# A hybrid state-space and attention block on eight cores: a new order of its first part, four-operation complex tables on GpSimd, and the squares of the last two x tiles summed on TensorE

## The chip, the cores and the metric

The kernel runs on all 8 cores of one Trainium2 chip. Each core has the engines TensorE (PE; PEld is its weight load), VectorE (DVE), ScalarE (ACT), GpSimd (POOL) and SyncE (SP, which only issues transfers here). Every core runs the same program for its own block of 128 query tokens, with its own transposed copy of the input; there is no traffic between cores. The metric is the time on the device in microseconds, that of the slowest core.

## The reference

One block of a model with 1,024 tokens and 1,024 features, in float32:

```python
h = rms_norm(x, g_pre_mix);  proj = h @ w_in
u_ssm, qkv_dsa, qkv_fox, f_logit = split(proj)          # 256 | 3*384 | 3*384 | 6 columns
y_ssm = s5_mixer(u_ssm, ...)                            # complex diagonal state space, 16 groups x 64 states
y_dsa = dilated_attention(q, k, v)                      # 6 heads, three (window, dilation) patterns
y_fox = forgetting_attention(q, k, v, log_sigmoid(f_logit + b_f))
mixed = concat(rms_norm(y_ssm), rms_norm(y_dsa), rms_norm(y_fox))   # with gains
x = x + rms_norm(mixed @ w_out)
gate, up = split(rms_norm(x) @ w_gate_up)
x = x + rms_norm((silu(gate) * up) @ w_down)
```

The change is in the first part: the first norm, the projection of `u_ssm`, the query and value projections, and the tables of the state space mixer. `rms_norm` needs, per token, the sum of the squares of x over the features. The mixer's tables are powers of complex numbers: `abar` to the 0th to 7th power (`pwb`), and the turns `e1` (128 positions) and `e8` (96 chunks of 8 positions), each for 8 pairs of groups on 128 partitions.

## The kernel before

All five engines have their instructions in an order written out by hand; they wait for each other with counting semaphores (`wait_ge`, `then_inc`). Each engine works through its own list in order, so a wait holds back everything behind it on that engine. SP's list is the order of the transfers.

Products in float32 are made of three matmuls: each operand is split into a rounded part `_hi` (a copy on ACT) and the rest `_lo` (a subtraction on DVE), and `three` adds hi x hi, lo x hi and hi x lo. So before a tile of x (`xt`, 128 features x 1,024 tokens, 8 tiles numbered k) can be used, ACT must have made `op_hi` (L545) and DVE `op_lo` (L913); the weights `w_u` come in five parts (`uh` L536, `ul`).

The first part, in order of time:

- **x loop** (k = 0 to 7). SP loads x tile by tile (L438 to L444). ACT makes `op_hi` and the square of the tile (L551; tile 0's goes to `rb`, the others alternate between the two halves of `sq`). DVE makes `op_lo` and adds the square to `rb` (`sq_added`). PE multiplies by `uh`/`ul` into PSUM banks 0 to 3 (L1507 to L1513 for tile 0, L1477 to L1479 in `three` for the others). PE begins with `keep_busy` (L1484), matmuls of an identity whose results are not used.
- **Token sums** (`token_sums`, L1499): `rb` holds the squares summed over tiles; eight matmuls with a column of ones sum it over the partitions, between the last matmuls of the x loop.
- **Scale.** DVE reads the sums (`rs`, L932), then splits the second half of the query weights (`qw_lo`); ACT makes Ln and Exp; DVE refines the result to `rn`, and makes `diag`, from which PE makes the broadcast `rb` (L1559).
- **Queries and values.** PE: first half of the queries, the `rb` broadcast, second half of the queries, value tile 0 (`dilated_values(0)`), the 16 transposes of `ud` (L1571), and so on. DVE: `slot_lo` (value weights), `m_re`, `ud` (the projection times the scale), `m_im`, `two`, the low parts of the first values and of the query (`q_lo`, L976). PE waits for `two` and `q_lo` before the transposes of L1588, which are followed by those of `mt` (L1593, copied out by ACT to `mb`, L633), of `uot` and the mixer's input matmuls (L1614, `xp_mm`).
- **Tables.** POOL makes `pwb` and `bbar` (`bb_set`), `e8` up to 64 columns (`e8_done`), the first four columns of `e1`, and from these and `e8` the rest of `e1` (`e1_done`). Every complex product is six operations (`cmul`, or the body of `table`). DVE makes the last 32 columns of `e8` after `mb_mm`, just before the first `turned_back`, the first of a row of elementwise products and scans that lead to `hs`. POOL and DVE lines all show as L1326 and L858, the helpers.

Behind this come the keys, the scores, the two attentions, the output projection and the feed-forward layer, which stream weight panels of 512 KB.

SBUF is laid out in regions that several tensors use at different times: `bbt` and `kf` share `gate_region`.

Of the kernel before, what the change touches and what calls it, by code (L numbers as in the profile page):

```python
# [108 lines left out]
S5_POOL = before(bb_set=1, e8_done=1, e1_done=1)  # L109
# [6 lines left out]
def block_kernel(nc, x_t, x_own, valid, lnc_dram, gains, ffn_gains, gain_rows, w_u, w_q, w_vd, w_vf, w_k, w_panels,  # L116
# [5 lines left out]
    with ctx:  # L122
# [5 lines left out]
        def sem_list(name, n):  # L128
# [7 lines left out]
            ("x_in", KT + 1), ("uf_in", len(U_PARTS)), ("k_in", 2), ("fb_in", 2), ("panel_in", len(RAW_SLOTS))))  # L136
# [100 lines left out]
        rI = region("gate_region", 2 * KB, [("bbt", [P, 2, 2, P], f32)], [("kf", [P, HALF], f32)])  # L237
# [18 lines left out]
        bbt, kf = rI["bbt"], rI["kf"]  # L256
# [38 lines left out]
        def input_parts(k):  # L295

            return [half(0), half(1)] if k == 0 else [slice(0, SEQ)]
# [134 lines left out]
        def _(sync):  # L432
# [89 lines left out]
        def _(act):  # L522
# [33 lines left out]

            act.wait_ge(rb_step, 1)
# [71 lines left out]
            act.wait_ge(s5_pe, S5_PE["bbt_mm"] + 1)  # L629
            act.activation(bbt[:].rearrange("p r n s -> p (r n) s"), quarters(7), ACT.Copy).then_inc(s5_act, 1)  # L630
# [217 lines left out]
        def _(dve):  # L848
# [61 lines left out]
            for k in range(KT):  # L910
                for cols in input_parts(k):
                    dve.wait_ge(x_high, k + 1 + (k > 0 or cols.start > 0))
# [36 lines left out]
            shape = (P, NJ, TS, CH)  # L949
            a_re, a_im = (pwb[:, r].rearrange("p l j -> p j l").unsqueeze(3).to_broadcast(shape) for r in range(2))  # L950
            b_re, b_im = (bbar[:, r].unsqueeze(2).to_broadcast(shape) for r in range(2))
            m_re, m_im = (mt[:, r].rearrange("p j (s c) -> p j s c", s=TS) for r in range(2))
            u1, u2 = (mb[:, r].rearrange("p j (s c) -> p j s c", s=TS) for r in range(2))
            dve.wait_ge(s5_pool, S5_POOL["bb_set"] + 1)
            tt(u1, a_re, b_re, ALU.mult)
            link(tt(u2, a_im, b_im, ALU.mult))
            link(tt(m_re, u1, u2, ALU.subtract))

# [20 lines left out]


# [44 lines left out]
            dve.wait_ge(s5_pe, S5_PE["mb_mm"] + 4)  # L1025
            rest = NC - ST
            w_re, w_im = (wp[:, r, 9, :].unsqueeze(2).to_broadcast((P, NJ, rest)) for r in range(2))
            tt(e8[:, 0, :, ST:NC], e8[:, 0, :, 0:rest], w_re, ALU.mult)
            tt(hs[:, 0, :, 0:rest], e8[:, 1, :, 0:rest], w_im, ALU.mult)
            tt(e8[:, 1, :, ST:NC], e8[:, 0, :, 0:rest], w_im, ALU.mult)  # L1030
            link(tt(hs[:, 1, :, 0:rest], e8[:, 1, :, 0:rest], w_re, ALU.mult))
# [960 lines left out]
```

## Time and profile before

| | us |
|---|---|
| median of 3 runs | 376.31 (375.39 to 377.78) |
| the profiled execution | 375.67 |
| its span on the slowest core (core 5) | 373.9 |
| spans of the eight cores | 370.7 to 373.9 |
| PE busy in the span | 349.0 (93%) |
| DVE / ACT / POOL busy | 265.7 (71%) / 196.4 (53%) / 109.3 (29%) |

The profile is of one execution. A row of a timeline gives the start in us from the beginning of the span, the duration, the engine, the line, the operation with output and inputs, and the count of merged instructions; in square brackets stands the idle time of the engine before it, and what ended it. A float32 matmul of 128 or fewer columns shows as two records here (`x10` for five). The times of single matmuls overlap, so the distance between starts is what one costs. A row of the stretches gives the busy time of each engine, then the granted clock of PE as a share of 2.4 GHz, the mean busy share of the 16 DMA engines, and GB/s.

### The profile page before, as it was taken

Reading aid. Unit: us, or ns where it says so; the run is one execution under the profiler, and the core shown is the slowest. Engines: PE = TensorE matmul, PEld = TensorE weight load, DVE = VectorE, ACT = ScalarE, POOL = GpSimd, SP = SyncE. Lnnn points to the kernel's source line nnn. Section 1 sums busy time; section 2 is a strip of 40 time slices with the busy share of each in tenths; the row PEclk is TensorE's granted clock in tenths of the full one; section 3 lists DMA queues with packets and bytes.
Section 4 is the critical chain, followed back from the end, with each engine's and each line's share of the span. In section 5 each row is a group of like instructions: output and inputs, shape, how many; then the busy total and the mean of one; then the engine's idle time right before and its main releaser. Section 6 shows DMA issues by size and latency. Waiting matters only on the chain.

```text
span 373.9 us, 5086 instructions; the slowest of 8 cores (370.7 to 373.9 us)
## 1 busy us (share of the span) xinstructions
PE 349.0 (93%) x1878; PEld 301.7 (81%) x1878; DVE 265.7 (71%) x376; ACT 196.4 (53%) x320; POOL 109.3 (29%) x148
## 2 busy tenths in 40 slices
PE   6699779999979999999999999997999999999993
PEld 5478679999859979878999987785788888888882
DVE  3698896999998448754411135778999877777873
ACT  4887636312025744544311134778897666666642
POOL 5899999990258301354000010000000000000000
PEclk9989998999999799999999999999888888888999
DMA  5996300004312501661100199388999999998001
GB/s 91 297 316 229 113 3 0 2 2 151 134 41 73 168 0 20 209 226 58 57 2 0 32 306 344 114 251 263 305 353 331 351 309 329 336 349 301 3 1 56
DMA packets 18989, 60.98 MB, mean 163 GB/s; under 512 B 2312, under 2 KB 4616, under 8 KB 18964
## 3 DMA queue, kind: packets, MB, share of 16 engines
q1 hardware_dynamic: 18964, 60.66, 50.3%
q8 instruction: 15, 0.25, 0.3%
q14 instruction: 10, 0.08, 0.1%
HBM read 60.10 MB, written 0.55 MB: 162 GB/s over the span
## 4 chain that ended last, share of the span: by engine, by line
PE 72%; DVE 19%; issue 3%; DMA 3%; ACT 2%; SPq 1%; DVEq 0%; ACTq 0%
PE ps L1477 21%; PE ps L1478 20%; PE ps L1479 20%; DVE tm L858 4%; DMA xt<-x_t 3%; PE ps L1701 2%; PE ps L1688 2%; DVE zz L1010 2%; DVE hs L858 2%; DVE zz L858 1%; DVE slot_lo L858 1%; DVE e L858 1%; ACT slot_hi L679 1%; PE ps L1876 1%; DVE mb L858 1%
## 5 line engine op out<-in xcount | busy, mean ns | idle before, releaser
L1477 PE MATMUL ps<-slot_hi,op_hi 128*128 128x384 f32 (+1 forms) x120 | 41.9, 349 | 0.0
L1326 POOL TENSOR_TENSOR k_lo<-kf,k_hi 128x512 fp32r<-128x512 f32 (+2 forms) x11 | 16.8, 1530 | 85.4 <-ACT k_hi L604 85.4
L1478 PE MATMUL ps<-slot_lo,op_hi 128*128 128x384 f32 (+1 forms) x120 | 41.1, 342 | 0.0
L1479 PE MATMUL ps<-slot_hi,op_lo 128*128 128x384 f32 (+1 forms) x120 | 40.8, 340 | 0.0
L1477 PE MATMUL ps<-op_hi,kw_hi 128*128 128x512 f32 (+2 forms) x96 | 36.4, 379 | 1.8 <-DVE kf L858 1.7
L1478 PE MATMUL ps<-op_lo,kw_hi 128*128 128x512 f32 (+2 forms) x96 | 35.2, 366 | 0.0
L1479 PE MATMUL ps<-op_hi,kw_lo 128*128 128x512 f32 (+2 forms) x96 | 35.2, 366 | 0.0
L969 DVE SCALAR_TENSOR_TENSOR vs<-ps,rn,vs 128x384 fp32r<-128x384 f32 x14 | 8.6, 617 | 28.3 <-ACT vs L580 28.0
L604 ACT ACTIVATE k_hi<-kf 128x512 fp32r<-128x512 f32 (+2 forms) x12 | 6.7, 561 | 36.0 <-DVE kf L858 36.0
L858 DVE TENSOR_TENSOR split_a<-panel_raw,split_a 128x1024 fp32r<-128x1024 f32 x21 | 24.9, 1217 | 1.0 <-ACT split_a L703 1.0
L1477 PEld LDWEIGHTS ps<-slot_hi,op_hi 128*128 128x128 f32 x120 | 22.9, 191 | 0.3 <-issue 0.2
L1478 PEld LDWEIGHTS ps<-slot_lo,op_hi 128*128 128x128 f32 x120 | 23.0, 191 | 0.0
L1479 PEld LDWEIGHTS ps<-slot_hi,op_lo 128*128 128x128 f32 x120 | 22.9, 190 | 0.0
L1477 PEld LDWEIGHTS ps<-op_hi,kw_hi 128*128 128x128 f32 x96 | 18.9, 197 | 4.6 <-issue 1.9
L580 ACT ACTIVATE vs<-ps,rn 128x384 fp32r<-128x384 f32 x14 | 8.1, 579 | 26.7 <-PE ps L1479 26.7
L703 ACT ACTIVATE split_a<-panel_raw 128x1024 fp32r<-128x1024 f32 x21 | 21.4, 1053 | 0.0
L1479 PEld LDWEIGHTS ps<-op_hi,kw_lo 128*128 128x128 f32 x96 | 18.8, 196 | 2.5
L1478 PEld LDWEIGHTS ps<-op_lo,kw_hi 128*128 128x128 f32 x96 | 18.9, 197 | 2.1
L831 ACT ACTIVATE hid_hi_t<-ps 128x256 fp32r<-128x256 f32 x11 | 4.2, 385 | 30.0 <-PE ps L1876 30.0
L858 DVE TENSOR_TENSOR pt<-ps,pt 128x512 fp32r<-128x512 f32 (+1 forms) x24 | 14.3, 619 | 8.0 <-ACT pt L664 7.8
L1477 PE MATMUL ps<-split_a,h_hi 128*128 128x512 f32 x44 | 19.0, 432 | 0.0
L1479 PE MATMUL ps<-split_a,h_lo 128*128 128x512 f32 x44 | 18.9, 430 | 0.0
(343 smaller groups left out, 1004.7 us busy)
## 6 DMA issues: line engine op xcount, KB each, us to landing
panel_raw<-w_panels SPq DMA_DIRECT2D x30, 512.0 KB, 9.4
more<-w_panels SPq DMA_DIRECT2D x14, 512.0 KB, 12.1
raw_d<-w_panels SPq DMA_DIRECT2D x14, 512.0 KB, 12.0
xt<-x_t SPq DMA_DIRECT2D x7, 512.0 KB, 12.1
raw_m<-w_panels SPq DMA_DIRECT2D x7, 512.0 KB, 11.2
kw_raw<-w_k SPq DMA_DIRECT2D x6, 512.0 KB, 4.2
fb<-cum_scratch SPq DMA_DIRECT2D x6, 512.0 KB, 6.7
raw_h<-w_panels SPq DMA_DIRECT2D x5, 512.0 KB, 12.2
```

The costliest lines, as they stand in the source:

```text
L580: act.activation(vs[:, m, :, 0:DH], ps[:, bank, 0:ATT_W].rearrange("p (h d) -> p h d", d=DH), ACT.Copy, scale=rn[:, m:m + 1]).then_inc(v_h ...
L604: act.activation(k_hi[:, n % 2, cols], kf[:, 0:cols.stop - cols.start], ACT.Copy).then_inc(k_high, 1)
L703: act.activation(panel(i)[0], raw(i), ACT.Copy).then_inc(panel_high, 1)
L858: return dve.tensor_tensor(out, a, b, op)
L969: dve.scalar_tensor_tensor(out=vs[:, m, :, DH:2 * DH], in0=ps[:, bank, 0:ATT_W].rearrange("p (h d) -> p h d", d=DH), scalar=rn[:, m:m + 1] ...
L1010: return dve.tensor_tensor_scan(out=row, data0=decay[:].rearrange("p j c -> p (j c)"), data1=row, initial=0.0, op0=ALU.mult, op1=ALU.add)
L1326: return pool.tensor_tensor(out, a, b, op)
L1477: pe.matmul(out, w_hi, x_hi, start=first, stop=False)
L1478: pe.matmul(out, w_hi, x_lo, start=False, stop=False)
L1479: return pe.matmul(out, w_lo, x_hi, start=False, stop=last)
L1688: last = pe.transpose(ps[:, 4 + b, tok(m % 4)], pr[:, tok(m)], ident[:])
L1701: last = pe.matmul(ps[:, 6, 0:2 * P], vs[:, m, u % NH, :], pt[:, m].rearrange("p a n -> p (a n)"), start=m == seen_tiles(u, 0).start, stop ...
```

## The change

- **Tile 1 in halves.** x tile 1, like tile 0, is loaded, split and multiplied in two halves of 512 tokens. The weights' splits `u_high` and `u_low` come ahead of the wait for the x tile that needs them.
- **PE's order within a tile**: all hi x hi, then lo x hi, then hi x lo, with a wait for each operand of its own, instead of one wait for `op_lo` ahead of `three`. Six `keep_busy` matmuls stand behind tile 0.
- **Squares of tiles 6 and 7** stay in the two halves of `sq`; DVE doesn't add them. `token_sums` sums three parts for each of the 8 token tiles, in one block ahead of the last two matmuls of the x loop.
- **Order behind it.** PE: both halves of the queries, then the `rb` broadcast, then value tile 0 in two halves. ACT: first half of the value weights ahead of Ln. DVE: `ud` ahead of `m_re`.
- **Tables.** `times` makes a complex product in four operations, two of them on the real and imaginary part together, with `far_tmp` (in `gate_region`) as its scratch; `e8` is made by POOL up to 96 columns, and DVE's part of it is gone. ACT's copy to `bbt` waits until the first columns of `e1` are there (`e1_near`).

```diff
+        rI = region("gate_region", 2 * KB, [("bbt", [P, 2, 2, P], f32)], [("kf", [P, HALF], f32)],
+                    [("far_tmp", [P, 2, NJ, NC - ST], f32)])
...
-            return [half(0), half(1)] if k == 0 else [slice(0, SEQ)]
+            return [half(0), half(1)] if k < 2 else [slice(0, SEQ)]
+        ADDED = KT - 2
+        def inputs_by(k, h):
+            return 2 * k + h + 1 if k < 2 else k + 3
... SP
+                if k == 1:
+                    for h in range(2):
+                        sync.dma_start(xt[:, 1, half(h)], x_t[:, 1, half(h)]).then_inc(x_in[KT + 1 if h else 1], 16)
+                    continue
... ACT
             for k in range(KT):
+                if k and U_PARTS[u_part(k)].start == k:
+                    u_high(u_part(k))
                 act.wait_ge(x_in[k], 16)
...
+            def value_weights_high(h):
+                act.wait_ge((slot_in, slot_late_in)[h], 16)
+                act.activation(slot_hi[:, KH[h], :], slot_raw[:, KH[h], :], ACT.Copy).then_inc(w_high, 1)
+            value_weights_high(0)
             act.wait_ge(rb_step, 1)
             act.activation(rs[:, 1, :], rs[:, 0, :], ACT.Ln).then_inc(ln_done, 1)
...
+            value_weights_high(1)
...
             act.wait_ge(s5_pe, S5_PE["bbt_mm"] + 1)
+            act.wait_ge(s5_pool, S5_POOL["e1_near"] + 1)
             act.activation(bbt[:].rearrange("p r n s -> p (r n) s"), quarters(7), ACT.Copy).then_inc(s5_act, 1)
... DVE
-                if k:
+                if 0 < k < ADDED:
                     dve.wait_ge(sq_done, k + 1)
...
+            (ud, value_low and query_low stand here now, ahead of m_re)
             tt(u1, a_re, b_re, ALU.mult)
             link(tt(u2, a_im, b_im, ALU.mult))
             link(tt(m_re, u1, u2, ALU.subtract))
-            (ud, value_low and query_low stood here)
...
-            dve.wait_ge(s5_pe, S5_PE["mb_mm"] + 4)
-            rest = NC - ST
-            tt(e8[:, 0, :, ST:NC], e8[:, 0, :, 0:rest], w_re, ALU.mult)
-            (five more operations)
             dve.wait_ge(s5_pe, S5_PE["xp_mm"] + 1)
             turned_back(prefix_inputs(0), prefix_inputs(1), e8, NC, zz8)
... POOL
-            def cmul(o_re, o_im, a_re, a_im, b_re, b_im, t1, t2):
-                tt(t1, a_re, b_re, ALU.mult)
-                (five more operations)
+            def times(out, a, b_re, b_im, t):
+                tt(out, a, b_re, ALU.mult)
+                link(tt(t, a, b_im, ALU.mult))
+                tt(out[:, 0], out[:, 0], t[:, 1], ALU.subtract)
+                link(tt(out[:, 1], out[:, 1], t[:, 0], ALU.add))
... in table
+                while have < n:
+                    new = min(have, n - have)
+                    w_re, w_im = (wp[:, r, b, :].unsqueeze(1).unsqueeze(3).to_broadcast((P, 2, NJ, new)) for r in range(2))
+                    times(e[:, :, :, have:have + new], e[:, :, :, 0:new], w_re, w_im, far_tmp[:, :, :, 0:new])
+                    have, b = have + new, b + 1
-            table(e8, 3, ST)
+            table(e8, 3, NC)
             pool.sem_inc(s5_pool, 1)
             table(e1, 1, near)
+            pool.sem_inc(s5_pool, 1)
... PE
+            def token_sums():
+                pe.wait_ge(sq_added, ADDED - 1)
+                pe.wait_ge(sq_done, KT)
+                for m in range(NT):
+                    parts = [rb[:, tok(m)], sq[:, 0, tok(m)], sq[:, 1, tok(m)]]
+                    for i, part in enumerate(parts):
+                        last = pe.matmul(ps[:, 4, m:m + 1], part, ones_f[:, 0:1], start=i == 0, stop=i == 2)
+                last.then_inc(sq_mm, 1)
...
+            for k in range(KT):
+                for sides in ([0], [1]) if k < 2 else (range(2),):
+                    (wait uf_high, x_high)   projected(uh, op_hi, k, sides, first=k == 0)
+                    (wait uf_split)          projected(ul, op_hi, k, sides)
+                    (wait x_split)
+                    if k == KT - 1:
+                        projected(uh, op_lo, k, [0], last=True)
+                        token_sums()
+                        projected(uh, op_lo, k, [1], last=True).then_inc(u_mm, 1)
+                    else:
+                        projected(uh, op_lo, k, sides)
+                if k == 0:
+                    keep_busy(6)
...
             queries(qw_hi, qw_lo, range(KT // 2))
+            pe.wait_ge(w_split, 2)
+            queries(qw_hi, qw_lo, range(KT // 2, KT))
             pe.wait_ge(diag_done, 1)
             (the rb broadcast)
-            pe.wait_ge(w_split, 2)
-            queries(qw_hi, qw_lo, range(KT // 2, KT))
-            dilated_values(0)
+            dilated_values(0, range(KT // 2))
+            dilated_values(0, range(KT // 2, KT))
```

Words in round brackets on a line of the diff sum up lines that are left out or moved.

## Rows read from the trace of the kernel before

**Rows 1.** The page: busy time, share of the span and instructions of each engine

```profile
PE 349.0 (93%) x1878; PEld 301.7 (81%) x1878; DVE 265.7 (71%) x376; ACT 196.4 (53%) x320; POOL 109.3 (29%) x148
```

**Rows 2.** Timeline of PE, the x loop and the token sums

```profile
8.12 1.38 PE L1484 MATMUL ps<-ident 128*128 128x128 f32 x10 [0.58 <-DMA u_raw<-w_u]
...
15.98 0.50 PE L1477 MATMUL ps<-op_hi,uh 128*128 128x512 f32 x1 [2.59 <-DVE ul L858]
...
24.39 0.39 PE L1479 MATMUL ps<-op_hi,ul 128*128 128x512 f32 x1
...
35.59 0.39 PE L1479 MATMUL ps<-op_hi,ul 128*128 128x512 f32 x1
35.81 0.72 PE L1499 MATMUL ps<-ones_f,rb 128*128 128x1 f32 x6
36.40 0.48 PE L1477 MATMUL ps<-op_hi,uh 128*128 128x512 f32 x1
```

**Rows 3.** Timeline of PE, from the broadcast to the keys

```profile
43.18 1.98 PE L1559 MATMUL ps<-diag,ones_f 128*128 128x512 f32 x4 [1.91 <-DVE diag L858]
...
53.68 2.53 PE L1571 MATMUL ps<-ident,ud 128*96 128x128 f32 x16 [2.13 <-DVE ud L858]
...
63.05 0.60 PE L1588 MATMUL ps<-ident,two 128*128 128x128 f32 x4
...
111.18 0.44 PE L1477 MATMUL ps<-op_hi,kw_hi 128*128 128x448 f32 x1 [1.70 <-DVE kf L858]
```

**Rows 4.** Stretches: busy time, then granted clock, DMA share, GB/s

```profile
18.00:20.00 2.00, 2.00 (x6) 1.61 (x5) 2.00 (x3) 2.00 (x3) 1.92 (x3) 0.50 0.97 348
...
40.00:50.00 10.00, 8.09 (x41) 6.78 (x40) 9.83 (x11) 7.76 (x12) 9.76 (x9) 1.00 0.31 107
50.00:60.00 10.00, 7.87 (x46) 7.50 (x45) 9.80 (x12) 3.42 (x11) 9.45 (x16) 0.83 0.01 2
```

**Rows 5.** Timeline of DVE, from the sums to the keys

```profile
39.09 0.17 DVE L932 TENSOR_SCALAR rs<-ps 128x8 f32<-128x8 f32 x1 [3.12 <-PE ps L1499]
...
46.85 2.76 DVE L858 TENSOR_TENSOR mb<-pwb,bbar 128x1024 f32<-128x1024 f32 x2
...
51.05 2.48 DVE L858 TENSOR_TENSOR ud<-ps,rb 128x640 f32<-128x640 f32 x4
...
58.95 0.56 DVE L976 SCALAR_TENSOR_TENSOR q_lo<-ps,q_hi 128x384 fp32r<-128x384 f32 x1
...
65.50 0.47 DVE L858 TENSOR_TENSOR e<-e,wp 128x256 f32<-128x256 f32 x1 [0.86 <-PE ps L1593]
65.89 1.07 DVE L858 TENSOR_TENSOR hs<-e,wp 128x256 f32<-128x256 f32 x1
...
71.31 1.82 DVE L858 TENSOR_TENSOR tm<-ps,e 128x768 f32<-128x768 f32 x2
...
110.41 0.62 DVE L858 TENSOR_TENSOR kf<-ps,rb 128x448 f32<-128x448 f32 x1 [0.21 <-DVE hs L858]
```

**Rows 6.** Timeline of ACT, tiles 1 and 4 of x, and `bbt`

```profile
13.08 1.15 ACT L545 ACTIVATE op_hi<-xt,g_sb 128x1024 fp32r<-128x1024 f32 x1 [1.27 <-DMA xt<-x_t]
...
21.47 1.15 ACT L545 ACTIVATE op_hi<-xt,g_sb 128x1024 fp32r<-128x1024 f32 x1 [1.45 <-DMA xt<-x_t]
...
63.88 0.60 ACT L630 ACTIVATE bbt<-ps 128x512 f32<-128x512 f32 x1
```

**Rows 7.** Value weights: issue on SP; size and median us to landing

```profile
22.37 1.53 SPq L452 DMA_DIRECT2D slot_raw<-w_vd x2
...
slot_raw<-w_vd SPq DMA_DIRECT2D x2, 780.0 KB, 13.1
```

**Rows 8.** Timeline of POOL: start of `e8`, one step of it, `e1` behind its near part

```profile
28.04 0.11 POOL L1399 MEMSET e<- 128x8 f32 x1 [0.16 <-POOL bbar L1326]
...
43.35 1.94 POOL L1326 TENSOR_TENSOR ya<-e,wp 128x128 f32<-128x128 f32 x1
...
64.04 0.84 POOL L1326 TENSOR_TENSOR e<-e 128x384 f32<-128x384 f32 x1
```

More of the change, by code:

```diff
@@ L108 @@
 S5_DVE = before(ud_done=2, mt_done=1, xp_used=1, start_done=1, xo_used=1, h_done=1, y5_sum=1, glu_sum=1, y5_gated=1, y5_scaled=1)
-S5_POOL = before(bb_set=1, e8_done=1, e1_done=1)
+S5_POOL = before(bb_set=1, e8_done=1, e1_near=1, e1_done=1)
 NORMS = before(ssm=1, dsa=1, fox=1, z=2, x2=2, o=2)
@@ L255, in block_kernel @@
             rH[n] for n in ("sp", "pwb", "ang", "kr", "wp", "bbar", "scr", "wg", "row"))
-        bbt, kf = rI["bbt"], rI["kf"]
+        bbt, kf, far_tmp = rI["bbt"], rI["kf"], rI["far_tmp"]
         more = sb("more", [P, 3, D])
@@ L947, in _ @@
                    ALU.subtract).then_inc(w_split, 1)
[L949 to L957, printed above, removed]
             dve.wait_ge(rb_done, 1)
@@ L978, in query_low @@
                                          op1=ALU.subtract).then_inc(q_split, 1)
+            shape = (P, NJ, TS, CH)
+            a_re, a_im = (pwb[:, r].rearrange("p l j -> p j l").unsqueeze(3).to_broadcast(shape) for r in range(2))
+            b_re, b_im = (bbar[:, r].unsqueeze(2).to_broadcast(shape) for r in range(2))
+            m_re, m_im = (mt[:, r].rearrange("p j (s c) -> p j s c", s=TS) for r in range(2))
+            u1, u2 = (mb[:, r].rearrange("p j (s c) -> p j s c", s=TS) for r in range(2))
+            dve.wait_ge(s5_pool, S5_POOL["bb_set"] + 1)
+            tt(u1, a_re, b_re, ALU.mult)
+            link(tt(u2, a_im, b_im, ALU.mult))
+            link(tt(m_re, u1, u2, ALU.subtract))
             tt(u1, a_re, b_im, ALU.mult)
@@ L1386, in abar_powers @@
                     then = slice(TS - 1 - n - new, TS - 1 - n)
-                    a_re, a_im = (pwb[:, r, first, :] for r in range(2))
-                    b_re, b_im = (pwb[:, r, TS - 1 - n:TS - n, :].to_broadcast((P, new, NJ)) for r in range(2))
-                    cmul(pwb[:, 0, then, :], pwb[:, 1, then, :], a_re, a_im, b_re, b_im, scr[:, 0, 0:new, :], scr[:, 1, 0:new, :])
+                    b_re, b_im = (pwb[:, r, TS - 1 - n, :].unsqueeze(1).unsqueeze(1).to_broadcast((P, 2, new, NJ)) for r in range(2))
+                    times(pwb[:, :, then, :], pwb[:, :, first, :], b_re, b_im, scr[:, :, 0:new, :])
                     n += new
@@ L1514, in _ @@
-            for k in range(1, KT):
-                pe.wait_ge(uf_split, u_part(k) + 1)
-                pe.wait_ge(x_split, k + 2)
-                for h in range(2):
-                    for n in range(2):
-                        if k == KT - 1 and h == 1:
-                            token_sums(range(3) if n == 0 else range(3, 6))
-                        last = three(ps[:, 2 * n + h, :], uh[:, k, tok(n)], ul[:, k, tok(n)], op_hi[:, k, half(h)],
-                                     op_lo[:, k, half(h)], False, k == KT - 1)
@@ new lines, in projected @@
+            def projected(w, x, k, sides, first=False, last=False):
+                for h in sides:
+                    for n in range(2):
+                        ins = pe.matmul(ps[:, 2 * n + h, :], w[:, k, tok(n)], x[:, k, half(h)], start=first, stop=last)
+                return ins
+            for k in range(KT):
+                for sides in ([0], [1]) if k < 2 else (range(2),):
+                    pe.wait_ge(uf_high, u_part(k) + 1)
+                    pe.wait_ge(x_high, inputs_by(k, sides[-1]))
+                    projected(uh, op_hi, k, sides, first=k == 0)
+                    pe.wait_ge(uf_split, u_part(k) + 1)
+                    projected(ul, op_hi, k, sides)
+                    pe.wait_ge(x_split, inputs_by(k, sides[-1]))
+                    if k == KT - 1:
[6 more added lines that the diff above has]
+                    keep_busy(6)
```

73 lines of the change are left out of this document (10 added, 63 removed).

## Prediction

> **What bounds the kernel now.** I read the busy shares first: TensorE (PE) is busy 93% of the span, no other compute engine over 71% [rows 1]. What shortens the program is therefore idle PE time, PE work at the low clock, or a chain of another engine that PE waits for. PE's own timeline shows where that is in the part touched. PE stops 2.59 us before the matmuls of x tile 1 [rows 2], 1.91 us for `diag`, 2.13 us for `ud`, and 1.70 us for a key evacuation at 111 us [rows 3]. After the first stop the granted clock is 0.50 (1.2 GHz instead of 2.4) [rows 4]. The price of that: from 24.39 to 35.59 there are 48 matmuls in 11.20 us, 0.233 us each; the 29 from 15.98 to 24.39 take 8.41 us, and 29 x 0.233 = 6.77, so 1.64 us were lost [rows 2].
>
> Then VectorE's (DVE's) timeline [rows 5]. From 39.09 us, when the sums of squares are read, it is one nearly unbroken chain: the scale, `diag`, the splits of the value weights, `m_re` from 46.85, `ud` from 51.05, `q_lo` at 58.95, the tail of `e8` from 65.50, the first `turned_back` from 71.31, and the key evacuation of 110.41 for which PE stands waiting. So there are two paths to follow up to 111 us: PE's order and DVE's chain. Behind 111 us PE is the limit and has little idle time, so I let what is gained by then reach the end unchanged.
>
> **The sums of squares: 0.6 us earlier.** PE's six new `keep_busy` matmuls stand behind tile 0. Five of them are ten records lasting 1.38 us [rows 2]; six are about 1.5. Tile 0 ends near 13.2 (the stop before 15.98 began there), so tile 1 can start at 14.7, against 15.98. Its inputs are there: `op_hi` of tile 1 started at 13.08, when its transfer landed [rows 6]; a half is no later, and `u_high` and `ul` now come ahead of the wait for x. The extra SP issue is of the kind of which two take 1.53 us [rows 7], but the DMA engines are 97% busy then [rows 4]: bytes bound arrival, not issues, and I add nothing (at most 0.8 for later tiles). With no stop the clock should hold. The next late arrival is tile 4: its `op_hi` starts at 21.47 [rows 6], done about 22.5; PE wants it at 14.7 + 36 x 0.233 = 23.1. On DVE the additions of tiles 6 and 7 go, so tile 7's `op_lo` is ready near 31, before PE's 31.5.
>
> Against this stand the sums. Six token records take 36.40 - 35.81 = 0.59 us, 0.098 each [rows 2]. Before there are 16, now three parts x 8 tiles x 2 = 48: 4.7 us instead of 1.6, and nothing hides them. Two matmuls now stand behind the sums, so 82 are ahead: 14.7 + 82 x 0.233 + 4.7 = 38.5, against 39.09. Bounds: 1.0 later than before if the clock falls all the same (1.64), 0.7 earlier than 38.5 if tile 1 has less to wait for.
>
> **The new order behind the sums.** On ACT the first half of the value weights is now split ahead of Ln. Behind that wait stand Ln, Exp and with them the whole scale. Its two transfers are issued from 22.37 on, and 13.1 us is the middle time to landing [rows 7]: the first half is there about 35.5, plus 1.5 for the copy, 37.0. That is 1.5 us before 38.5, so it costs nothing; a later landing would cost one for one. PE does the second half of the queries before the `rb` broadcast, beside DVE's `qw_lo`, scale and `diag`, so the 1.91 us are filled. DVE does `ud` before `m_re`: the 4.2 us from 46.85 to 51.05 move behind it, and `ud` is done about 10.4 us after the sums are read, just when PE has finished the first value tile. The 2.13 us go too.
>
> But DVE still does the same work up to `q_lo`, 58.95 + 0.56 - 39.09 = 20.4 us [rows 5], and PE needs `q_lo` at L1588. Before, PE came there at 63.05 [rows 3], 24.0 after the sums, when DVE was long ready. Less the two stops and one stretch of low clock (0.83 over 50 to 60 us [rows 4], priced at 1.64 as above) PE comes 18.3 after them, and has a **new wait of about 2.2 us**: L1588 starts at 38.5 + 20.4 + 0.1 = 59.0. The gain there is 4.05, of which 0.6 is the term above and 3.45 the order.
>
> **From there along DVE's chain.** L1588 to `turned_back` is PE work and ACT copies, 71.31 - 63.05 = 8.26 us. The tail of `e8` on DVE, 5.8 us from 65.50, ends at the same moment, so its removal alone gives nothing there; it leaves DVE idle for about 5 us. `turned_back` starts at 67.3, and the 4.05 stands. From 71.31 to 110.41 DVE takes 39.1 us. GpSimd (POOL) runs beside the first part of it, and that stretches DVE: one 256-element operation takes 0.47, the next of the same shape 1.07 [rows 5], 0.6 more. With POOL mostly done by then, I take off half of three such delays, 0.9 (bounds 0 and 1.8).
>
> Two terms go the other way. Half clock followed the stop before tile 1 and the one before `ud`, but not the one before the `rb` broadcast (1.00 over 40 to 50 us) [rows 4]. The new wait is of that length: 0.7, somewhat under half of 1.64 (0 to 1.64). And POOL's operations get longer, so a DVE operation can stand behind a longer one: half of one such delay, 0.3 (0 to 1.8).
>
> Sum: -0.6 - 3.45 - 0.9 + 0.7 + 0.3 = **-3.9 us**. PE doesn't take it back: L1588 to 111.18 was 48.1 us, 1.70 of it waiting [rows 3], so it comes to the keys at 59.0 + 46.4 + 0.7 = 106.1, and DVE's evacuation is at 106.5. The profiled execution took 375.67 us (span 373.9 and 1.8 around it), so 371.8; the median of the runs shown is 0.64 above it, and I forecast **372.4**.
>
> **POOL, at no cost as long as it is early.** `times` replaces six operations by four, two of them of double size, and `e8` now runs to 96 columns. `bbt` on ACT now waits for `e1_near`, because `far_tmp` lies in its memory; queued behind it on ACT are the `mb` and `uot` copies, for which PE waits. `bbt` started at 63.88 [rows 6], 0.83 after L1588; it is wanted at 59.8 now. Before, the near part of `e1` was ready at 64.04 [rows 8]. 384 elements take 0.84 us there, while 128 took 1.94 in DVE's chain [rows 8]: what POOL pays is per collision more than per element. By count: 54 `tensor_tensor` from 28.04 to 64.04 are 0.67 us each, 36 are 24 us; the eight operations fewer ahead of the tables start them about 4.5 us earlier: 23.5 + 24 = 47.5. By elements: 23.5 + 36.0 + 3.4 for 1,536 more = 62.9. I take 53, nearer the count: 6.8 us of cover, and 3.1 us late at the far end.
>
> The Trainium skill (SBUF — State Buffer, Who interferes with whom) says that a VectorE instruction with two SBUF inputs contends with a GpSimd instruction that reads SBUF. The trace agrees (1.07 against 0.47 us). By that rule the longer GpSimd operations speak against this change, and the term of 0.3 could be its upper bound, which would give 373.9.
>
> **Rivals.**
> 1. *The new wait on `e1_near` decides (slower).* If merging saves POOL nothing and its start doesn't move, `e1_near` comes at 64.04 + 3.4 = 67.4, 7.6 behind 59.8: 372.4 + 7.6 = 380.0. The whole gain is gone from 63.7 on. For it: 64.04 is late already by this measure. Against it: 26 operations fewer on POOL up to there. Chance 0.07.
> 2. *The new wait brings the low clock, or POOL's longer operations hold DVE.* 1.64 instead of 0.7 gives 373.3, 1.8 instead of 0.3 gives 373.9, both 374.8. For it: rows 4 and 5; against: the clock didn't fall after each stop, and DVE has 5 us to spare behind `q_lo`. Chance 0.22.
> 3. *The first part gains nothing.* The low clock comes anyway near 17 us and the sums cost 3.1 more: they are read at 40.1, so 374.0. For it: the sums' price [rows 2]; against: no stop remains. Chance 0.13.
> 4. *More than forecast:* the clock holds, nothing holds DVE, all the relief comes, tile 1 is earlier: 372.4 - 0.7 - 0.3 - 0.9 - 0.7 = 369.8. Chance 0.10.
>
> **How the numbers follow.** The forecast has the remaining 0.48: 372.4, its own range 371.0 to 373.3. One per cent is 3.76 us, about what a measurement of this kernel can tell from no change; faster by that means below 372.5. There lie some 0.36 of the forecast, rival 4's 0.10 and a little of rival 3: 0.47. Slower (above 380.1) is half of rival 1 and a little for a wait I don't see: 0.05. Within 1% is the rest, 0.48. The range takes in rivals 2, 3 and 4 and ends short of rival 1: 369.6 to 376.0.
>
> **What would show it.** Right: no stop before tile 1 and full clock to 36 us; 48 token records in 4.7 us; sums read near 38.5; no wait before the `rb` broadcast or `ud`; a wait of about 2 us at L1588's work; `turned_back` near 67; `e1_near` near 53. Wrong: a `bbt` long after that wait, half clock from 17 to 21 us, Ln held back by the weights, or PE waits behind 111 us that grow by what was gained.

## The result, and the profile after

The changed kernel takes 383.56 us (median of all 6 runs, 381.93 to 394.56) where the kernel before takes 376.42 us beside it: a ratio of 1.0163, 95% interval 1.0115 to 1.0212, where 372.4 us was forecast. In some executions of either kernel the cores of a die run slower at a lower clock; ratios here, and the times of the experiments, come from the other executions alone. The profiled execution of after took 381.93 us (slowest core 6, span 380.1), 6.26 more than that of before (375.67).

The page's busy times, columns as in [rows 1]:

```profile
PE 358.5 (94%) x1922; PEld 311.7 (82%) x1922; DVE 262.0 (69%) x369; ACT 196.8 (52%) x321; POOL 101.0 (27%) x122
```

DVE has 3.7 us less to do, POOL 8.3 less, PE 9.5 more. So DVE and POOL have less work than before and the kernel is slower all the same; where PE's extra time lies has to be looked for. PE's timeline on core 6, which answers to [rows 2, 3] (L1492 is now the token sums, L1554 the `rb` broadcast, L1565 the `ud` transposes, L1582 those of `two`, which were L1588):

```profile
11.41 1.50 PE L1475 MATMUL ps<-ident 128*128 128x128 f32 x12
12.66 0.71 PE L1499 MATMUL ps<-op_hi,uh 128*128 128x512 f32 x2
...
34.07 0.31 PE L1492 MATMUL ps<-ones_f,rb 128*128 128x1 f32 x2
34.24 0.68 PE L1492 MATMUL ps<-ones_f,sq 128*128 128x1 f32 x4
...
40.66 0.99 PE L1492 MATMUL ps<-ones_f,sq 128*128 128x1 f32 x4
41.52 1.20 PE L1499 MATMUL ps<-op_lo,uh 128*128 128x512 f32 x2
...
47.83 1.88 PE L1554 MATMUL ps<-diag,ones_f 128*128 128x512 f32 x4
53.84 1.91 PE L1565 MATMUL ps<-ident,ud 128*96 128x128 f32 x16
...
66.66 1.09 PE L1582 MATMUL ps<-ident,two 128*128 128x128 f32 x4 [4.80 <-DVE q_lo L980]
67.53 3.62 PE L1587 MATMUL ps<-ident,mt 128*128 128x128 f32 x16
```

Three of the four stops of before are gone (no bracket at 12.66, 47.83 and 53.84). In their place stand token sums of 7.45 us (34.07 to 41.52) and one stop of 4.80 us. The granted clock of the same core, stretches as in [rows 4]:

```profile
20.00:36.00 16.00, 16.00 (x71) 13.64 (x69) 11.96 (x10) 13.37 (x13) 14.98 (x25) 0.81 0.73 240
36.00:40.00 4.00, 4.00 (x27) 4.00 (x28) 0.00 (x0) 0.00 (x0) 3.77 (x7) 0.70 0.00 0
40.00:44.00 4.00, 4.00 (x15) 3.81 (x16) 2.31 (x3) 2.08 (x5) 3.92 (x4) 0.50 0.00 0
...
68.00:72.00 4.00, 4.00 (x20) 4.00 (x19) 2.58 (x3) 2.77 (x5) 3.92 (x4) 0.50 0.00 0
```

It falls to 0.50 (1.2 GHz) while PE does nothing but token sums, with no stop at all ahead, and again behind the stop for `q_lo`. VectorE's timeline answers to [rows 5], ScalarE's `bbt` to [rows 6], GpSimd's `e1` operations to [rows 8]:

```profile
41.69 0.17 DVE L946 TENSOR_SCALAR rs<-ps 128x8 f32<-128x8 f32 x1 [8.82 <-PE ps L1492]
...
51.01 2.47 DVE L872 TENSOR_TENSOR ud<-ps,rb 128x640 f32<-128x640 f32 x4
53.40 3.65 DVE L872 TENSOR_TENSOR mb<-pwb,bbar 128x1024 f32<-128x1024 f32 x2
57.09 1.75 DVE L872 TENSOR_TENSOR mt<-mb 128x1024 f32<-128x1024 f32 x1
58.87 3.89 DVE L872 TENSOR_TENSOR mb<-pwb,bbar 128x1024 f32<-128x1024 f32 x2
...
65.97 0.54 DVE L980 SCALAR_TENSOR_TENSOR q_lo<-ps,q_hi 128x384 fp32r<-128x384 f32 x1
...
77.67 1.82 DVE L872 TENSOR_TENSOR tm<-ps,e 128x768 f32<-128x768 f32 x2 [7.09 <-PE ps L1608]
...
116.56 0.62 DVE L872 TENSOR_TENSOR kf<-ps,rb 128x448 f32<-128x448 f32 x1 [0.21 <-PE ps L1470]
...
67.78 0.60 ACT L644 ACTIVATE bbt<-ps 128x512 f32<-128x512 f32 x1 [5.15 <-PE ps L1582]
...
52.55 0.84 POOL L1330 TENSOR_TENSOR e<-e 128x384 f32<-128x384 f32 x1 [0.18 <-POOL e L1330]
...
54.15 1.82 POOL L1330 TENSOR_TENSOR e<-e 128x384 f32<-128x384 f32 x1
...
59.66 2.02 POOL L1330 TENSOR_TENSOR e<-e,turn_tmp 128x384 f32<-128x384 f32 x1
```

The place of the loss can be read as a ledger, each term a difference of rows (the slowest core of each, core 6 after, core 5 before):

| step | forecast | measured | from |
|---|---|---|---|
| sums read | -0.6 | +2.6 | 41.69 against 39.09 |
| from there to `two` on PE | -3.45 | +1.0 | 66.66 - 41.69 = 25.0 against 63.05 - 39.09 = 24.0 |
| from `two` to the first `turned_back` | +0.7 | +2.75 | 77.67 - 66.66 = 11.0 against 8.26 |
| from there to the key evacuation that PE waits for | -0.9 + 0.3 | -0.2 | 116.56 - 77.67 = 38.9 against 110.41 - 71.31 = 39.1 |
| sum | -3.9 | +6.15 | the executions differ by 6.26 |

Core 5 of before came late to `two` (63.05, where the median of its eight cores is 61.5), so the second term looks small here. Between the medians of the eight cores the sums come 1.8 us later, `two` 4.9 and the first `turned_back` 6.3: there the stretch from the sums to `two` costs most.

Behind that key evacuation nothing is lost or won (263.5 us to the end of the span in both). One core of the same execution goes another way. Core 4, span 370.7 against 377 to 380 on the others, VectorE and then GpSimd:

```profile
38.12 0.17 DVE L946 TENSOR_SCALAR rs<-ps 128x8 f32<-128x8 f32 x1 [5.25 <-PE ps L1492]
...
51.93 2.36 DVE L872 TENSOR_TENSOR mb<-pwb,bbar 128x1024 f32<-128x1024 f32 x2
54.32 1.23 DVE L872 TENSOR_TENSOR mt<-mb 128x1024 f32<-128x1024 f32 x1
...
69.65 1.82 DVE L872 TENSOR_TENSOR tm<-ps,e 128x768 f32<-128x768 f32 x2 [4.54 <-PE ps L1608]
...
58.23 1.69 POOL L1330 TENSOR_TENSOR e<-e 128x384 f32<-128x384 f32 x1 [0.18 <-POOL e L1330]
```

There the sums are read 3.6 us earlier and GpSimd's 384-element operations begin 5.7 us later, when VectorE is through with most of `mb` and `mt`: 1.2 us for each of these 1024-element operations instead of 1.75 to 1.95. The first `turned_back` comes 8.0 us earlier.

### The profile page after: what moved, and what is told of

Its sections match the earlier page's. It is cut to its first block, busy times and chain, and to the rows that moved or that the text cites. A ratio compares the mean times of both kernels' runs of the same rounds, so it can differ in the third digit from the quotient of the medians.

```text
span 380.1 us, 5142 instructions; the slowest of 8 cores (370.7 to 380.1 us)
## 1 busy us (share of the span) xinstructions
PE 358.5 (94%) x1922; PEld 311.7 (82%) x1922; DVE 262.0 (69%) x369; ACT 196.8 (52%) x321; POOL 101.0 (27%) x122
## 4 chain that ended last, share of the span: by engine, by line
PE 75%; DVE 19%; issue 3%; ACT 2%; POOL 0%; DVEq 0%; POOLq 0%; ACTq 0%
PE ps L1468 19%; PE ps L1469 18%; PE ps L1470 18%; PE ps L1499 6%; PE ps L1695 2%; PE ps L1682 2%; DVE tm L872 2%; DVE mb L872 2%; PE ps L1492 2%; PE ps L1475 2%; DVE split_a L872 2%; DVE split_c L872 1%; DVE hs L872 1%; DVE zz L1024 1%; DVE slot_lo L872 1%
## 5 line engine op out<-in xcount | busy, mean ns | idle before, releaser
L872 DVE TENSOR_TENSOR split_a<-panel_raw,split_a 128x1024 fp32r<-128x1024 f32 x21 | 24.9, 1219 | 1.0 <-ACT split_a L717 1.0
L1468 PEld LDWEIGHTS ps<-slot_hi,op_hi 128*128 128x128 f32 x120 | 22.9, 191 | 0.9 <-DVE slot_lo L872 0.5
L593 ACT ACTIVATE vs<-ps,rn 128x384 fp32r<-128x384 f32 x14 | 8.1, 578 | 26.7 <-PE ps L1470 26.7
L717 ACT ACTIVATE split_a<-panel_raw 128x1024 fp32r<-128x1024 f32 x21 | 21.4, 1052 | 0.0
L669 ACT ACTIVATE pr<-ps,nm 128x704 f32<-128x704 f32 (+1 forms) x12 | 11.8, 982 | 15.6 <-DVE nm L1091 15.6
L1468 PE MATMUL ps<-split_a,h_hi 128*128 128x512 f32 x44 | 19.1, 434 | 0.0
## 6 DMA issues: line engine op xcount, KB each, us to landing
raw_d<-w_panels SPq DMA_DIRECT2D x14, 512.0 KB, 11.4
xt<-x_t SPq DMA_DIRECT2D x6, 512.0 KB, 10.1
```

The source lines that it names most:

```text
L593: act.activation(vs[:, m, :, 0:DH], ps[:, bank, 0:ATT_W].rearrange("p (h d) -> p h d", d=DH), ACT.Copy, scale=rn[:, m:m + 1]).then_inc(v_h ...
L669: act.activation(pr[:, cols], two_banks(SCORE_BANK[u])[:, at], ACT.Exp, scale=-1.0, bias=nm[:, u:u + 1], accum_out=den[:, u:u + 1]).then_i ...
L717: act.activation(panel(i)[0], raw(i), ACT.Copy).then_inc(panel_high, 1)
L872: return dve.tensor_tensor(out, a, b, op)
L1468: pe.matmul(out, w_hi, x_hi, start=first, stop=False)
```

## The experiments

Theory A: GpSimd's tables, earlier now, put their long operations beside VectorE's chain, `q_lo` is late and PE stands waiting for it. Theory B: the 48 token sums, 7.45 us, are the loss. Theory C: the price is the wait for `q_lo` and the half clock behind it. Theory D: it is the clock of 0.81 in the x loop on two cores (6 and 7; from 20 to 36 us the kernel before had 0.85 and 0.87 on the same two). All runs below were on chips on which the kernel before is faster than beside the result, and each ratio is to the kernel before on the same chip. It takes 367.6 us (hold_far, dve_adds, hold_adds, tables6), 367.3 (after_again, before_tables, order_only, quiet_fill) or 367.7 (before_sq, after_fill, quiet2, quiet_fill2). Where no interval is given, the time rests on one execution (after_again: two).

| kernel | time, us | ratio to before | sums read | from there to the end of `q_lo` | `q_lo` ends |
|---|---|---|---|---|---|
| after again | 373.18, 376.62 | 1.016, 1.026 | 37.8 to 41.9 | 25.0 to 25.8, two cores 22.7, 22.9 | 66.1 to 67.0, two cores 60.5, 61.3 |
| hold_far | 367.24 | 1.0015 (0.9979 to 1.0050) | 38.3 to 41.6 | 20.8 to 22.4 | 60.6 to 62.5 |
| dve_adds | 366.15 | 0.9968 (0.9944 to 0.9991) | 34.3 to 37.5 | 23.0 to 24.4 | 58.1 to 60.6 |
| hold_adds | 366.40 | 0.9974 (0.9953 to 0.9995) | 34.4 to 37.4 | 23.0 to 23.3 | 57.4 to 60.6 |
| tables6 | 366.36 | 0.997 | 36.8 to 40.4 | 20.2 to 21.4 | 58.2 to 61.1 |
| order_only | 365.87 | 0.996 | 34.1 to 38.8 | 19.0 to 21.6 | 53.1 to 59.2 |
| before_tables | 369.82 | 1.007 | 37.9 to 39.7 | 23.8 to 25.4 | 62.0 to 64.8 |
| before_sq | 369.81 | 1.0067 (1.0047 to 1.0087) | 43.2 to 44.9 | 20.4 to 21.3 | 64.2 to 65.6 |
| after_fill | 369.91 | 1.006 | 38.4 to 41.6 | 24.9 to 26.7, one core 22.7 | 65.5 to 66.5, one core 61.1 |
| quiet2 | 366.36 | 0.9960 (0.9929 to 0.9992) | 34.2 to 37.3 | 19.8 to 23.1 | 54.0 to 59.1 |
| quiet_fill2 | 364.72 | 0.9920 (0.9901 to 0.9939) | 34.1 to 36.3 | 18.9 to 20.6 | 53.9 to 55.2 |

The last three columns are of the profiled execution, over its cores, from VectorE's timeline (`rs` and `q_lo`); before had 38.3 to 40.8, 20.1 to 20.7 and 58.7 to 61.5 in the one execution of it that was traced, that of [rows 5].

**The control: after_again, the changed kernel on another chip.**

> The changed kernel itself, beside the experiments, since the first four kernels ran on a chip on which the kernel before takes 367.6 us and TensorE has the full clock through the x loop, which it had not where the change was timed first. Theory A (VectorE beside POOL's long operations, then the wait of TensorE for q_lo and the half clock behind it): the loss is there on this chip too, q_lo ends at 65 to 66.5 us on most cores, ratio 1.013 to 1.018. Theory D (the 0.81 clock of the x loop on the other chip made the loss): ratio 0.998 to 1.006. If A holds, the kernel with the table e1 held, at 1.0015, has taken back 4 to 6 us.

The lower of its two times is 5.9 us over the kernel before, at a granted clock of 1.00 from 24 to 32 us on all cores. Theory D falls: the loss is the same without the 0.81. Two cores (spans 363.6 and 363.1, the rest 369.3 to 371.4) escape it in the way of core 4 above.

**hold_far: GpSimd's far part of `e1` waits for `mt`.**

```
             pool.wait_ge(q_mm, 1)
+            pool.wait_ge(s5_dve, S5_DVE["mt_done"] + 1)
```

> The changed kernel, but POOL waits with the far part of the table e1 (the 384-element operations, 1.8 to 2.0 us each beside VectorE) until VectorE is through with mt. Nothing is left out. Theory A (these operations beside VectorE's mb and mt made each of VectorE's 1024-element operations 1.75 to 1.95 us instead of 1.2 to 1.4): mb and mt fall back to 1.2 to 1.4 us each, the stretch from the read sums to the end of q_lo from 24.8 to about 20.5 us, the wait of TensorE for q_lo from 4.7 to about 1 us, and the time from about 383 to about 378 us (ratio to before 1.004). Theory B (the token sums are what is late) and theory D (the low clock in the x loop): the sums are read as late as in the changed kernel and the end moves by less than 1 us, ratio 1.013 to 1.018. A third way: the table e1 ends so late (about 82 us instead of 74.5) that VectorE's second turning back waits for it and the gain comes back as that wait.

VectorE on core 3, and the first held operation of GpSimd:

```profile
53.11 2.35 DVE L872 TENSOR_TENSOR mb<-pwb,bbar 128x1024 f32<-128x1024 f32 x2
55.49 1.23 DVE L872 TENSOR_TENSOR mt<-mb 128x1024 f32<-128x1024 f32 x1
...
70.26 1.82 DVE L872 TENSOR_TENSOR tm<-ps,e 128x768 f32<-128x768 f32 x2 [5.00 <-PE ps L1609]
...
60.98 0.84 POOL L1330 TENSOR_TENSOR e<-e 128x384 f32<-128x384 f32 x1 [8.41 <-DVE two L999]
```

One wait on an engine that has time takes back the whole loss, though the sums are read as late as ever. A holds: the six operations of `mb` and `mt` cost 7.2 us on every core instead of 10.7 to 11.05, PE's wait falls to 0.2 to 0.6, from `two` to the first `turned_back` it takes 8.3 us again on every core, and `e1` is not late for the second turning back.

**dve_adds: the squares added on VectorE again, 16 token sums.**

```
-        ADDED = KT - 2
+        ADDED = KT
...
-                    parts = [rb[:, tok(m)], sq[:, 0, tok(m)], sq[:, 1, tok(m)]]
-                    for i, part in enumerate(parts):
-                        last = pe.matmul(ps[:, 4, m:m + 1], part, ones_f[:, 0:1], start=i == 0, stop=i == 2)
+                    last = pe.matmul(ps[:, 4, m:m + 1], rb[:, tok(m)], ones_f[:, 0:1], start=True, stop=True)
```

> The changed kernel, but the squares of the last two x tiles are added on VectorE again and the token sums are 16 one-column products instead of 48. Nothing is left out. Theory B (the 48 products, 7.5 us on the slowest core, and the clock that falls during them are the loss): the sums are read about 2 us earlier than in the changed kernel (about 39.5 instead of 41.7), and the time falls by about 2 us, to ratio 1.010. Theory A alone (the loss is VectorE beside POOL, later): the two additions of about 1.1 us each on VectorE eat what the products gave, and the time stays within 1 us, ratio 1.014 to 1.019.

PE, then VectorE and GpSimd on core 0:

```profile
35.40 1.84 PE L1490 MATMUL ps<-ones_f,rb 128*128 128x1 f32 x16
37.11 0.71 PE L1497 MATMUL ps<-op_lo,uh 128*128 128x512 f32 x2
...
37.28 0.17 DVE L946 TENSOR_SCALAR rs<-ps 128x8 f32<-128x8 f32 x1 [0.57 <-PE ps L1490]
...
53.55 3.64 DVE L872 TENSOR_TENSOR mb<-pwb,bbar 128x1024 f32<-128x1024 f32 x2
...
52.40 2.03 POOL L1330 TENSOR_TENSOR far_tmp<-e,wp 128x512 f32<-128x512 f32 x1
```

B holds too, and by more than expected: the 16 products take 1.71 us (37.11 - 35.40), VectorE's two additions fill time in which it waited for the sums (8.82 us on core 6 of the changed kernel, 0.57 on core 0 here), and `q_lo` ends 6 to 8 us earlier. A isn't gone: GpSimd's 512-element steps of `e8` now stand beside `mb` and `mt`, which take 10.4 to 11.1 us as before. That is why **hold_adds**, both edits, adds nothing:

> Both edits together: POOL's far part of e1 held until mt is done, and the squares added on VectorE with 16 token sums. If A and B both hold and add up: sums read at about 39.5, q_lo done at about 60, time about 376 us, ratio 0.998 to 1.000. If only A holds: as the kernel with the held table alone, ratio about 1.004. If neither: 1.013 or more.

The wait holds the far part of `e1`, and that was no longer beside the chain; `mb` and `mt` take 10.4 to 11.1 us as without it.

**One part alone: tables6 (the new order and 48 sums, the old tables), order_only (the new order; old tables, 16 sums), before_tables (the old kernel with the new tables), before_sq (the old kernel with 48 sums).** Their edits are the parts of the change's diff undone or applied: `times` against `cmul` with the tail of `e8`, and `ADDED` with `token_sums`.

> The changed kernel's order of the first part and its token sums on TensorE, but with the tables as they were: six operations a step, e8 up to 64 columns on POOL, its tail on VectorE. Nothing is left out. Theory A (the new tables put POOL's long operations beside VectorE's chain): POOL's long operations come later again, mb and mt take 1.2 to 1.5 us each, the time is about 378 us, ratio 1.003 to 1.006, in spite of the tail of e8 being back on VectorE. If the new order itself or the token sums make the loss: 382 us or more, ratio 1.014 or more.

> The changed kernel's order of the first part alone: tables of six operations as before, the squares added on VectorE, 16 token sums. Theory A: without the new tables and without the 48 products the order is a gain: sums read at 36 to 37.5 us, q_lo at 57 to 58.5, ratio 0.990 to 0.995. Rival: TensorE waits for q_lo behind its shorter queue and loses the clock there, as it does in the kernel with VectorE's additions (q_lo 58 to 60, first turning back at 69 to 70 all the same): ratio 0.996 to 1.000.

> The kernel before with the new tables alone (four operations a step, e8 whole on POOL, its tail gone from VectorE, the wait of bbt for e1's near part); the old order and the old token sums stay. Theory A: POOL's 384-element operations come earlier and stand beside VectorE's mb and mt, which take 1.5 to 1.9 us each instead of 1.4, q_lo 2 to 4 us later, ratio 1.003 to 1.010. What the forecast had assumed (VectorE's chain keeps its length, its relief of 3.6 us behind kw_lo is worth 0.9): ratio 0.996 to 0.999.

> The kernel before with one part of the change alone: the squares of the last two x tiles are not added on VectorE, the token sums are 48 one-column products instead of 16, in the places of the old order. Theory B (48 products are paid on TensorE's path: 16 of them took 2.2 us before, 48 take 6.5 us at the full clock in the changed kernel): the sums are read 2 to 3 us later, ratio 1.003 to 1.008. What the forecast had assumed (the products take the place of VectorE's last two additions, sums read as early or 0.6 us earlier): ratio 0.997 to 1.001.

Of before_tables, VectorE and GpSimd on core 1; of before_sq, VectorE and the granted clock on core 5, in this order:

```profile
48.37 4.06 DVE L860 TENSOR_TENSOR mb<-pwb,bbar 128x1024 f32<-128x1024 f32 x2
...
49.31 2.03 POOL L1318 TENSOR_TENSOR far_tmp<-e,wp 128x512 f32<-128x512 f32 x1
```

```profile
43.61 0.17 DVE L934 TENSOR_SCALAR rs<-ps 128x8 f32<-128x8 f32 x1 [10.16 <-PE ps L1504]
...
38.00:42.00 4.00, 4.00 (x26) 3.71 (x25) 0.00 (x0) 0.00 (x0) 3.77 (x10) 0.73 0.00 0
42.00:46.00 4.00, 4.00 (x16) 4.00 (x16) 2.36 (x4) 2.16 (x4) 3.84 (x7) 0.50 0.72 262
```

In the old order the tables alone cost 2.6 us (369.82 - 367.25) and the 48 sums alone 2.1 (369.81 - 367.67). The forecast had the tables as a gain of 0.6 (-0.9 + 0.3) and the additional products as a cost of 3.1. In before_sq the sums were read 4.9 us later than in the trace of [rows 5] (medians of the cores), where theory B expected 2 to 3. In the new order either of them alone costs under 1 us against order_only, and both together 7.

That is less sure for tables6: four of its five executions had one core at 370.6 to 372.9 us, at a clock of 0.963 to 0.975 like its fellows, and 366.36 is the one without. hold_far had such a core in two of nine executions (370.1 and 367.8), dve_adds and order_only had none. No trace of such a core is on record, and the reason stays open.

The table above fits what the traced executions took: against order_only (`q_lo` done at 55.0, median of the cores) the tables make it 4.3 us later by a longer chain (dve_adds, 59.3), the 48 sums 5.3 later by a later start (tables6, 60.3), and both together 11.4 (66.4). In these four kernels something else covers it up to about 60 us, and what lies beyond is paid.

In order_only what covers it is GpSimd. The order alone gains 1.4 us, not 3.45. That lies in the range that its expectation gave to the rival (0.996 to 1.000), but it came another way: PE's wait for `q_lo` is only 0.5 to 2.0 us. The order brings the first `turned_back` to 63.3 to 65.1 us on seven of eight cores, where tables6 has 66.6 to 70.8, yet the first score maximum comes at 109.1 to 111.6, no earlier than in tables6 (109.3 to 110.9). VectorE of order_only on core 2:

```profile
63.34 1.82 DVE L871 TENSOR_TENSOR tm<-ps,e 128x768 f32<-128x768 f32 x2
...
75.04 0.91 DVE L871 TENSOR_TENSOR tm<-zz,e 128x8 f32<-128x8 f32 x2
75.98 0.76 DVE L871 TENSOR_TENSOR scr<-tm 128x8 f32<-128x8 f32 x1
...
83.30 2.36 DVE L871 TENSOR_TENSOR tm<-ps,e 128x1024 f32<-128x1024 f32 x2 [0.66 <-POOLq L1455]
...
107.69 0.62 DVE L871 TENSOR_TENSOR kf<-ps,rb 128x448 f32<-128x448 f32 x1 [0.21 <-DVE hs L871]
```

The chain of 8-element operations from 75.04 takes 6.8 us to the end of `start` at 81.9, beside GpSimd's `e1`; in hold_far, with GpSimd done (core 0), it takes 2.1 us (81.92 to 84.05). Then VectorE waits for the end of `e1`, 0.48 to 0.66 us on seven of eight cores. From the first `turned_back` to the key evacuation that PE waits for it is 44.35 us on this core (107.69 - 63.34), against 39.1 in [rows 5]. So most of what the order wins is lost again there.

**after_fill: 12 products ahead of the wait for `q_lo`.**

```
+            dilated_values(2, range(KT // 2))
             pe.wait_ge(s5_dve, S5_DVE["mt_done"] + 1)
             pe.wait_ge(q_split, 1)
```

(The other half of this value tile takes the old place of this one, behind the `bbt` transposes.)

> The changed kernel, but the first half of the third value tile (12 products, about 2.1 us at the full clock) stands ahead of TensorE's wait for q_lo, and its second half behind the bbt transposes. Theory C (the 4.2 to 4.8 us for which TensorE stands still, and the half clock behind it, are the price of the late q_lo): the wait falls to about 2.3 us, the clock behind it is less low, and the time falls by 2 to 3.5 us, from 1.016 to 1.007 to 1.011. If the path runs through VectorE after q_lo and not through TensorE: within 0.5 us of the changed kernel, ratio 1.014 to 1.018.

PE on core 0, and the granted clock there:

```profile
65.87 0.63 PE L1583 MATMUL ps<-ident,two 128*128 128x128 f32 x4 [2.53 <-DVE q_lo L980]
66.33 1.91 PE L1588 MATMUL ps<-ident,mt 128*128 128x128 f32 x16
...
68.00:72.00 4.00, 4.00 (x42) 3.79 (x42) 1.62 (x2) 2.33 (x8) 3.84 (x5) 1.00 0.01 4
```

The wait is about 2 us shorter, and on this core the clock doesn't fall behind it: the `mt` transposes take 1.91 us instead of 3.62. From 68 to 72 us it is 1.00 on five cores; on the others (2, 5 and 6) it is 0.65 to 0.82, and they are the three longest (366.8 to 368.1, the rest 361.4 to 365.8). The time is 3.3 us under after_again's lower one, so C holds for a good half of the loss, by one execution of each. What is left of the wait stays, since `q_lo` is as late as in the changed kernel.

**quiet_fill and quiet2: a version that beats both.** VectorE's additions, the fill, `e1`'s near part ahead of `e8`, and the long steps of `e8` behind `mt` (with their temporaries in the idle tile `more`, so `bbt` waits for nothing):

```
+                    if have == NC - ST:
+                        pool.wait_ge(s5_dve, S5_DVE["mt_done"] + 1)
...
-            table(e8, 3, NC)
-            pool.sem_inc(s5_pool, 1)
             table(e1, 1, near)
+            table(e8, 3, NC)
             pool.sem_inc(s5_pool, 1)
```

> The changed kernel with the squares added on VectorE, and with POOL's tables arranged so that its long operations keep out of VectorE's chain: e1's near part first, then e8 up to 32 columns, then a wait for mt, then the two last steps of e8 (512 elements an operation) and the far part of e1 (temporaries in a tile that is idle then, so bbt waits for nothing); and the first half of the third value tile stands ahead of TensorE's wait for q_lo, in place of behind the bbt transposes. Theory A: mb and mt at 1.2 us each, slot_lo at 1.8, q_lo done at 56 to 58 us, TensorE's wait for it under 2 us, first turning back at 65 to 66, ratio 0.984 to 0.990. If the clock falls all the same behind a short wait: 0.992 to 0.997. If POOL's e8 then comes too late for the first turning back: VectorE waits for POOL there, and the ratio is 0.997 to 1.003.

> The kernel with VectorE's additions, the fill and both long steps of e8 behind mt once more, for an interval. Its undisturbed cores took 360 to 362.5 us where those of the kernel before took 362.5 to 365: ratio 0.992 to 0.996. It beats the kernel before if the interval ends below 1; if the undisturbed cores misled, 0.998 to 1.002.

The first of these gave no time to compare; the second gives 0.9920 (0.9901 to 0.9939). What each of its parts gives was not tried. VectorE on core 0, the held step of GpSimd, and PE at `two`:

```profile
49.98 2.36 DVE L871 TENSOR_TENSOR mb<-pwb,bbar 128x1024 f32<-128x1024 f32 x2
...
54.21 1.05 POOL L1329 TENSOR_TENSOR e<-e,wp 128x512 f32<-128x512 f32 x1 [5.35 <-DVE two L998]
...
56.55 0.60 PE L1582 MATMUL ps<-ident,two 128*128 128x128 f32 x4
```

No wait is left at `two`, and `q_lo` ends earlier than the 56 to 58 us that were expected. The expected 0.984 to 0.990 didn't come all the same: as with the order alone, the stretch behind the first `turned_back` became longer. To the first key evacuation it takes 28.6 us (median of the cores), 30.2 in order_only and 25.7 in before. In **quiet2** only the last step of `e8` waits (`have == ST`), so that GpSimd ends earlier:

> The kernel with VectorE's additions, the fill and POOL's long operations behind mt, but only the last step of e8 (64 to 96 columns) waits for mt; the step from 32 to 64 runs as soon as it can. In the kernel with both steps held, TensorE had 1.5 us in hand at q_lo, and VectorE's second turning back waited for POOL's e1 until 82.3 us. If POOL's end is what the turning back waits for: e1 is done about 5 us earlier, q_lo about 2 us later, and the undisturbed cores' spans fall from 361.5 to about 359.5 us, ratio 0.987 to 0.991. If VectorE's loss beside the 512-element operations eats it: 361 to 362 us, ratio 0.993 to 0.996.

Its median is above that of quiet_fill2 (366.36 and 364.72), but the intervals overlap. `mb` and `mt` take 8.0 to 10.1 us, against 7.2 to 8.3. The expected 2 us didn't come, and that VectorE pays for what GpSimd wins is likely, not shown.

## Why the prediction was wrong, by its steps

- **No stop before tile 1:** right, and twelve `keep_busy` records took 1.50 us as forecast. That the token sums began at 34.07, against 33.8 (14.7 + 82 x 0.233), is luck: on core 6 tile 1 began at 12.66, 2 us earlier than forecast, and the 82 matmuls took 21.4 us instead of 19.1, at a clock of 0.81 from 20 us on.
- **"48 token records in 4.7 us", and with them "the sums 0.6 us earlier": failed.** They took 7.45 us on core 6, and the sums were read at 38.1 to 41.7 over the cores, against 38.5. At the full clock six take 0.67 us behind the first six (core 2 of after_again), against 0.59 [rows 2]: 5.3 us for the 48 by that, which is near the forecast, and less than the 6.5 from which before_sq's expectation started. But while they ran the clock fell to 0.50, and six took 1.28. The forecast had the low clock only behind a stop; here there was none. In before_sq the products stand between wide matmuls, as the 16 did before, and the clock falls there too.
- **No wait before the `rb` broadcast or `ud`:** right on this core, and Ln wasn't held back by the weights.
- **"DVE still does the same work up to `q_lo`", 20.4 us: failed, and it is the largest.** The work is the same, its duration isn't: 24.8 us on core 6, since `mb` and `mt` took 11.03 instead of 8.52 and the 8-element operations behind Ln about 1.6 more. This is the mechanism of rival 2, which the term of 0.3 (bounds 0 to 1.8) was to cover. It was taken as one delay behind one longer operation, so that rival 2 ended at 374.8; in fact six 1024-element operations in a row each paid 0.5 to 0.7 over the 1.2 that they take on core 4. And it was weighed against 5 us that DVE has to spare behind `q_lo`, when it hit the chain ahead of `q_lo`, where nothing is spare. hold_far takes most of this away and nothing else, and the ratio goes from 1.016 to 1.0015. dve_adds takes away only the late sums, and 0.9968 is left: a chain almost as long (23.0 to 24.4 us) hurts less when it starts earlier. So the loss is the two together, and either remedy takes it back.
- **The new wait of 2.2 us, and 0.7 for the clock: right in kind, too small.** The wait was 4.80 (25.0 - 20.2, where the forecast had 20.5 - 18.3), and from `two` to `turned_back` it took 11.0 us instead of 8.26: 2.75 for the clock. On core 4, with a wait of 1.14 and the clock at 1.00, that stretch took 8.3.
- **0.9 of relief for VectorE behind `turned_back`:** 0.2 on core 6.
- **What is gained by 111 us reaches the end, with 39.1 us from `turned_back` to the keys:** held in the changed kernel (38.9), where that chain came late, but failed where it came early. In order_only it took 44.35 on core 2, beside GpSimd's `e1`. So the forecast's gain of 3.9 would not have come without the loss either: hold_far is level with before, and the order alone gains 1.4.
- **Rival 1, the wait on `e1_near`:** didn't occur. The near part was done at 52.4, forecast 53, and `bbt` started 0.03 us after its transposes. The 53 was met by two misses that cancel: POOL began `e8` at 26.20, not 23.5, and took 26.2 us to there, not 29.5. And what the forecast had as cover did the harm: earlier meant beside `mb` and `mt`.

The Trainium skill (SBUF — State Buffer, Who interferes with whom) holds that a VectorE instruction with two SBUF inputs contends with a GpSimd instruction that reads SBUF, and that the shared port pair is an exclusive lock. On the contention this case's traces agree: from 53.40 to 64.54 us on core 6 VectorE's six operations, 1.22 each on core 4, and the five of GpSimd that lie wholly beside them, 0.84 or 1.02 alone, add up to 7.3 + 4.6 = 11.9 us, where 11.1 passed. The sum is more than the time that passed, so the rows don't show that each holds the other up for its whole duration. `ud`, which reads one operand from PSUM, took 2.47, and GpSimd's operations beside it what they take alone: 0.25 for 32 elements, which on core 4 took 1.10 and 1.30 beside `mb` and `mt`.

## What to carry to other kernels

Two engines that alternate on one resource have one schedule: where GpSimd becomes earlier or its operations longer, ask which of VectorE's operations it will now stand beside, and price each of them with the sum of both durations (11.9 us for the 11.1 here), not with one delay. A side engine with time to spare can be held by a wait behind the chain that sets the end: one line took back the whole loss, and in hold_adds, where the wait held the wrong operations, nothing. And of a change in several parts each part should be priced with the others in place, since here two parts, each nearly free in the new order by the executions traced, cost 7 us together.

## What was not expected of the hardware

- The granted clock fell to 0.50 with TensorE busy throughout, during one-column products: 0.70 from 36 to 40 us and 0.50 from 40 to 44 on core 6, 0.73 and 0.50 in before_sq. Sixteen in a line left it at 1.00 on core 0 of dve_adds, while core 1 of the same execution showed 0.86 from 32 to 36 us and 0.71 from 36 to 40; what sets it apart stays open.
- Small operations are held too: a chain of 8-element operations of VectorE went from 2.1 to 6.8 us beside 384- and 224-element operations of GpSimd.
- Eight cores with the same program took two ways through it, spans of 363 or 370 us (after_again). The short ones are those on which VectorE reached `mb` before GpSimd's far part of `e1` began.
